# A fused float32 model on one core: the last layer's output laid out with tokens down the partitions

## The diff under test

In the last layer the down projection makes the hidden activations stationary and lets the weights move, so that its result has tokens down the partitions: four banks of 128 tokens by 512 features per half of the columns. `X` is turned to the same layout at the beginning of the layer, 8 turns of 4 transposes each on TensorE, copied out by ScalarE. ScalarE squares each block and sums it along its row in the same instruction; the reciprocal root is then one number per partition. The gain is loaded once as a row repeated over all partitions. The result is stored in eight pieces, one for each block of 128 tokens and half of the columns. The second group's short weight piece (2 tiles of rows) is taken first instead of last. Empty lines and the declarations of six new semaphores are left out of the diff.

```diff
@@ -356,6 +362,14 @@
+def splits(kt_all, first=4):
+    out = [(0, first)]
+    while sum(out[-1]) < kt_all:
+        out.append((sum(out[-1]), min(4, kt_all - sum(out[-1]))))
+    return out
 def plan_weights(io):
     plan = []
@@ -363,10 +377,10 @@
         src = w[r0:r0 + nk * P, c0:c0 + n].rearrange("(k p) n -> p k n", p=P)
         plan.append((name, [(slice(0, P), 0, nk, n, n, src)], True))
-    def linear(name, w, rows, c0, cols):
+    def linear(name, w, rows, c0, cols, split=None):
         for cg in range(0, cols, 512):
-            for r in range(0, rows, 512):
-                tiles(name, w, r, min(4, (rows - r) // P), c0 + cg, min(512, cols - cg))
+            for k0, nk in split or splits(rows // P):
+                tiles(name, w, k0 * P, nk, c0 + cg, min(512, cols - cg))
     w_in = io["dsa_w_in"][0]
     o2, o3 = Q_COLS + 2 * KV_COLS, Q_COLS + 2 * KV_COLS + IQ_COLS
@@ -406,7 +420,7 @@
                               w1[r:r + 512, u * D_FF2 + f * P:u * D_FF2 + f * P + 256]
                               .rearrange("(k p) n -> p k n", p=P)) for u in range(2)]
                     plan.append(("gu", parts, True))
-            linear("ffn_out", w2[g0 * P:(g0 + gn) * P, :], gn * P, 0, D)
+            linear("ffn_out", w2[g0 * P:(g0 + gn) * P, :], gn * P, 0, D, last_splits(gn) if tag == "2" else None)
     ffn("1")
     wm = io["w_mix_in_2"][0]
     plan.append(("gates", [(slice(0, P), 1024, KT, 16, 16, wm[:, 3072:3088].rearrange("(k p) n -> p k n", p=P))], True))
@@ -419,6 +433,11 @@
     linear("mix_out", io["w_mix_out_2"][0], D, 0, D)
     ffn("2")
     return plan
+def last_splits(kt_all):
+    return splits(kt_all, kt_all % 4 or 4)
 def piece_size(piece):
@@ -533,7 +552,8 @@
     return i, k.Wh[i % 2], k.Wl[i % 2]
-def linear_tensor(k, stage, name, kt_all, groups, xh, xl, x_signal, x_event, freed_by, after_strip=None, after_piece=None):
+def linear_tensor(k, stage, name, kt_all, groups, xh, xl, x_signal, x_event, freed_by, after_strip=None, after_piece=None,
+                  after_tile=None):
     pe, s, strips, n_pieces = k.pe, k.s, 0, 0
     for cg in range(groups):
@@ -547,6 +567,8 @@
                         pe.wait_ge(*x_signal.at(x_event(kt)))
                     w = slice((kt - k0) * 512 + o * P, (kt - k0) * 512 + o * P + P)
                     mm = mm3(pe, outs[o][:, :], wh[:, w], wl[:, w], xh[:, kt, :], xl[:, kt, :], kt == 0, kt == kt_all - 1)
+                    if after_tile and o == 0 and cg == 0:
+                        after_tile(kt)
                 events = [(stage, 4 * cg + o)] if k0 + nk == kt_all else []
                 if o == 3:
                     events += [("piece", i), (stage, "x", cg, k0)]
@@ -755,36 +777,6 @@
     cut_lo(k, 0)
     for j in range(KT):
         add_square(k, k.pool, k.s.ssq_pool, "dsa", j)
-def store_tensor(k, x_event):
-    pe, s = k.pe, k.s
-    for t in range(NB):
-        for half in range(2):
-            out = take(k, ("x_out", t, half), s.x, ("out", t, half))
-            for jj in range(4):
-                j = half * 4 + jj
-                pe.wait_ge(*s.x.at(x_event(j)))
-                mm = pe.transpose(out[:, jj * P:(jj + 1) * P], k.X[:, j, t * P:(t + 1) * P], k.c("ident"))
-            mm.then_inc(*s.turned.tick(("x_out", t, half)))
-def store_vector(k):
-    for t in range(NB):
-        for half in range(2):
-            k.dve.wait_ge(*k.s.turned.at(("x_out", t, half)))
-            k.dve.tensor_copy(k.xout[:, t, half * 512:half * 512 + 512],
-                              k.bank["x_out", t, half][:, :]).then_inc(*k.s.x.tick(("out", t, half)))
-def store_sync(k):
-    for t in range(NB):
-        k.sp.wait_ge(*k.s.x.at(("out", t, 1)))
-        k.sp.dma_start(k.io["out"][0][t * P:(t + 1) * P, :], k.xout[:, t, :]).then_inc(*k.s.stored.tick(t))
-    k.sp.wait_ge(*k.s.stored.at(NB - 1))
@@ -1336,6 +1328,12 @@
 def ffn_memory(k, tag, ctx):
     k.Fh, k.Fl = k.sb(f"f_hi{tag}", [P, NF[0], T], F32R, ctx), k.sb(f"f_lo{tag}", [P, NF[0], T], F32R, ctx)
     k.Y = k.sb(f"f_out{tag}", [P, KT, T], F32, ctx)
+    if tag == "2":
+        by_tokens = lambda ap: ap.rearrange("p k t -> p (k t)").rearrange("p (b d) -> p b d", b=NB)
+        k.x_by_tok, k.YT = by_tokens(k.Y[:, :, :]), by_tokens(k.X[:, :, :])
+        k.last_gain = k.sb("last_gain", [P, D], F32, ctx)
+        k.last_sums, k.last_stat = k.sb("last_sums", [P, 2, NB], F32, ctx), k.sb("last_stat", [P, NB], F32, ctx)
 def gate_of(o):
@@ -1345,6 +1343,17 @@
 def ffn_tensor(k, tag):
     s, stage = k.s, f"ffn{tag}"
+    def turn_x(j):
+        out = take(k, ("x_tok", j), s.x_tok, j)
+        k.pe.wait_ge(*s.x.at(("mixpost", j)))
+        for t in range(NB):
+            mm = k.pe.transpose(out[:, t * P:t * P + P], k.X[:, j, t * P:t * P + P], k.c("ident"))
+        mm.then_inc(*s.turned.tick(("x_tok", j)))
+    def turn_first(kt):
+        if kt < 4:
+            turn_x(kt)
     def rstd(n):
         if n == 1:
@@ -1352,6 +1361,8 @@
                 rstd_sum_tensor(k, stage, s.ssq, (s.rstd, "final_of_normed"), True)
             else:
                 rstd_sum_tensor(k, stage, s.ssq_pool)
+        if tag == "2" and 4 <= n < KT:
+            turn_x(n)
         if n == 2 and tag == "1":
             rstd_spread_tensor(k, stage, s.x, ("final", KT - 1))
         if n == 3:
@@ -1363,10 +1374,106 @@
             return (s.up_used if part else s.up_scaled), (tag, g, f)
         linear_tensor(k, ("gu", tag, g), "gu", KT, nu // 2, k.Hh, k.Hl, s.h_lo, lambda kt: (stage, kt), freed_by,
-                      None if g else rstd)
+                      None if g else rstd, after_tile=turn_first if tag == "2" and not g else None)
+        if tag == "2":
+            out_tokens_tensor(k, g, nu)
+            continue
         linear_tensor(k, ("f_out", tag, g), "ffn_out", nu, 2, k.Fh, k.Fl, s.u_lo, lambda kt: (tag, g, kt),
                       lambda o: (s.f_out, (tag, g, o)))
-    post_norm_tensor(k, "post" + tag)
+    if tag == "1":
+        post_norm_tensor(k, "post" + tag)
+def out_tokens_tensor(k, g, nu):
+    pe, s = k.pe, k.s
+    for cg in range(2):
+        outs = [take(k, ("f_tok", g, cg, t), s.f_out, ("2", g, cg, t), keep=True) for t in range(NB)]
+        for k0, nk in last_splits(nu):
+            i, wh, wl = take_weights(k, "ffn_out")
+            for t in range(NB):
+                ts = slice(t * P, t * P + P)
+                for kt in range(k0, k0 + nk):
+                    if cg == 0 and t == 0:
+                        pe.wait_ge(*s.u_lo.at(("2", g, kt)))
+                    w = slice((kt - k0) * T, (kt - k0) * T + T)
+                    mm = mm3(pe, outs[t][:, :], k.Fh[:, kt, ts], k.Fl[:, kt, ts], wh[:, w], wl[:, w], kt == 0, kt == nu - 1)
+                events = [("f_tok", g, cg, t)] if k0 + nk == nu else []
+                if t == NB - 1:
+                    events += [("piece", i), (("f_out", "2", g), "x", cg, k0)]
+                if events:
+                    mm.then_inc(*s.linear.tick(*events))
+                if k0 + nk == nu:
+                    k.bank.give(("f_tok", g, cg, t))
+def last_halves(cg):
+    return slice(cg * T, cg * T + T)
+def out_tokens_vector(k, g, nu):
+    dve, s = k.dve, k.s
+    if g == 0:
+        dve.wait_ge(*s.gain_loaded.at("gain"))
+        dve.tensor_scalar(k.last_gain[:, :], k.last_gain[:, :], 0.5, None, ALU.mult).then_inc(*s.gained.tick("gain"))
+        dve.wait_ge(*s.x_tok.at(KT - 1))
+        dve.wait_ge(*s.squared.at(("ffn2", KT - 1, 0)))
+    else:
+        dve.wait_ge(*s.gained.at("gain"))
+    for cg in range(2):
+        cs = last_halves(cg)
+        for t in range(NB):
+            y, b = k.YT[:, t, cs], k.bank["f_tok", g, cg, t][:, :]
+            dve.wait_ge(*s.linear.at(("f_tok", g, cg, t)))
+            if g == 0:
+                dve.tensor_copy(y, b).then_inc(*s.f_out.tick(("2", 0, cg, t)))
+                continue
+            dve.wait_ge(*s.f_out.at(("2", 0, cg, t)))
+            dve.tensor_tensor(y, y, b, ALU.add).then_inc(*s.f_out.tick(("2", 1, cg, t)))
+            dve.wait_ge(*s.f_out.at(("2", 1, cg, t)))
+            if cg == 0:
+                dve.wait_ge(*s.squared.at(("last", cg, t)))
+                dve.tensor_tensor(y, y, k.last_gain[:, cs], ALU.mult).then_inc(*s.gained.tick((cg, t)))
+                continue
+            yg, sums, stat = k.scratch[t % 2][:, :], k.last_sums, k.last_stat[:, t:t + 1]
+            dve.tensor_tensor(yg, y, k.last_gain[:, cs], ALU.mult).then_inc(*s.gained.tick((cg, t)))
+            dve.wait_ge(*s.squared.at(("last", 1, t)))
+            dve.tensor_tensor(stat, sums[:, 0, t:t + 1], sums[:, 1, t:t + 1], ALU.add).then_inc(*s.last_rstd.tick(("sum", t)))
+            dve.wait_ge(*s.last_root.at(t))
+            dve.reciprocal(stat, stat).then_inc(*s.last_rstd.tick(("inverse", t)))
+            dve.wait_ge(*s.last_rstd.at(("inverse", t)))
+            dve.wait_ge(*s.gained.at((1, t)))
+            for half, src in ((1, yg), (0, k.YT[:, t, last_halves(0)])):
```

(73 more changed lines are left out.)

## The program it belongs to

```python
def rmsnorm(x, g):
    x32 = x.astype(jnp.float32)
    y = x32 * lax.rsqrt(jnp.mean(x32 * x32, axis=-1, keepdims=True) + EPS)
    return (y * g.astype(jnp.float32)).astype(x.dtype)

def swiglu(x, w_in, w_out):
    gate, up = jnp.split(x @ w_in, 2, axis=-1)
    return (jax.nn.silu(gate) * up) @ w_out
...
        h = swiglu(rmsnorm(x, norm_ffn2_pre[l]), w_ffn2_in[l], w_ffn2_out[l])
        x = x + FFN_RESIDUAL_SCALE * rmsnorm(h, norm_ffn2_post[l])
    return x
```

## The kernel as it stood

| | |
|---|---|
| median of three executions | 2692.11 us (2687.97 to 2695.17) |
| profiled execution | 2690.41 us, span 2689.1 us |
| TensorE busy | 2466.3 us, 92% of the span |
| VectorE, ScalarE, GpSimd busy | 1018.6, 841.9, 1064.8 us |
| chain that ended last | TensorE 80%, VectorE 10%, ScalarE 4% |
| high cut of a weight piece of 2048 columns, ScalarE | 1.88 us |
| low cut of the same piece, GpSimd | 4.54 us |
| a pass over 128 x 512, ScalarE and VectorE | 0.63 and 0.69 us |

### Profiler output for the unedited kernel

One profiled execution on the slowest core, in us unless ns is written; L12 is line 12 of the kernel. 1 busy time (PEld: TensorE's weight loads), 2 busy tenths in 40 slices (PEclk: granted clock), 3 DMA queues, 4 the chain that ended last, 5 costly groups with the idle time before them and its releaser, 6 DMA issues.

```text
span 2689.1 us, 29853 instructions
## 1 busy us (share of the span) xinstructions
PE 2466.3 (92%) x12002; PEld 1922.9 (72%) x12002; DVE 1018.6 (38%) x1664; ACT 841.9 (31%) x1239; POOL 1064.8 (40%) x592
## 2 busy tenths in 40 slices
PE   7989999998997689989999989999969986999997
PEld 5666788886565466657888868888857765788885
DVE  3674420224742576354203232202254554321224
ACT  3344431332232233333313332312232352322221
POOL 5577444443232443124444433444334313344431
PEclk9999999998998699989999999999979978899998
DMA  4210223224121222122322222333222202133320
GB/s 148 63 32 23 88 95 104 100 94 151 47 65 59 46 46 48 34 94 81 105 97 94 94 80 83 104 94 94 65 77 96 84 1 78 52 105 95 94 94 32
DMA packets 166913, 210.79 MB, mean 78 GB/s; under 512 B 30517, under 2 KB 97546, under 8 KB 166442
## 3 DMA queue, kind: packets, MB, share of 16 engines
q1 hardware_dynamic: 165520, 205.91, 24.3%
q10 hardware_dynamic: 1258, 2.98, 0.4%
HBM read 199.69 MB, written 9.97 MB: 78 GB/s over the span
## 4 chain that ended last, share of the span: by engine, by line
PE 80%; DVE 10%; ACT 4%; issue 3%; POOL 2%; DMA 1%; SPq 0%; ACTq 0%; DVEq 0%; POOLq 0%
PE bank L520 23%; PE bank L522 22%; PE bank L521 22%; DVE h_lo L617 1%; PE bank L1912 1%; DVE score L914 1%; POOL prob L1036 1%; PE bank L1966 1%; DVE top L911 1%; DVE ssq L649 1%; ACT scratch L634 1%; DVE scratch L1506 1%; PE bank L2656 1%; PE bank L690 1%; DVE diag L681 1%
## 5 line engine op out<-in xcount | busy, mean ns | idle before, releaser
L503 POOL TENSOR_TENSOR w_lo<-raw,w_hi 128x2048 fp32r<-128x2048 f32 (+2 forms) x174 | 789.6, 4539 | 1270.9 <-ACT w_hi L472 1270.9
L520 PE MATMUL bank<-h_hi,w_lo 128*128 128x512 f32 x1832 | 736.2, 402 | 53.7 <-DVE h_lo L617 34.6
L522 PE MATMUL bank<-h_hi,w_hi 128*128 128x512 f32 x1832 | 722.5, 394 | 0.0
L521 PE MATMUL bank<-h_lo,w_hi 128*128 128x512 f32 x1832 | 722.3, 394 | 0.0
L472 ACT ACTIVATE w_hi<-raw 128x2048 fp32r<-128x2048 f32 (+2 forms) x174 | 327.1, 1881 | 793.0 <-PE bank L522 793.0
L520 PEld LDWEIGHTS bank<-h_hi,w_lo 128*128 128x128 f32 x1832 | 349.4, 191 | 162.3 <-issue 40.6
L521 PEld LDWEIGHTS bank<-h_lo,w_hi 128*128 128x128 f32 x1832 | 350.0, 191 | 74.6 <-issue 3.8
L522 PEld LDWEIGHTS bank<-h_hi,w_hi 128*128 128x128 f32 x1832 | 349.3, 191 | 74.3
L520 PE MATMUL bank<-u_hi,w_lo 128*128 128x512 f32 x512 | 199.2, 389 | 0.0
L522 PE MATMUL bank<-u_hi,w_hi 128*128 128x512 f32 x512 | 199.2, 389 | 0.0
L521 PE MATMUL bank<-u_lo,w_hi 128*128 128x512 f32 x512 | 199.2, 389 | 0.0
(11 more groups left out here) (391 smaller groups left out, 2998.4 us busy)
## 6 DMA issues: line engine op xcount, KB each, us to landing
raw<-in_w_ffn_in SPq DMA_DIRECT2D x88, 512.0 KB, 4.7
raw<-in_mlp_w_up SPq DMA_DIRECT2D x32, 1024.0 KB, 5.5
raw<-in_mlp_w_down SPq DMA_DIRECT2D x32, 1024.0 KB, 5.0
raw<-in_w_ffn_out SPq DMA_DIRECT2D x20, 1024.0 KB, 5.0
raw<-in_rwkv_w_rkv SPq DMA_DIRECT2D x12, 1024.0 KB, 5.0
raw<-in_w_mix_in SPq DMA_DIRECT2D x12, 1024.0 KB, 5.1
raw<-in_dsa_w_in SPq DMA_DIRECT2D x8, 1024.0 KB, 5.3
raw<-in_dsa_w_o SPq DMA_DIRECT2D x8, 512.0 KB, 6.2
```

The lines of the kernel that those rows point to most:

```text
L503: pool.tensor_tensor(k.Wl[w][:, 0:n], raw[:, 0:n], k.Wh[w][:, 0:n], ALU.subtract).then_inc(*s.w_lo.tick(i))
L520: pe.matmul(out, wl, xh, start=first, stop=False)
L521: pe.matmul(out, wh, xl, start=False, stop=False)
L522: return pe.matmul(out, wh, xh, start=False, stop=last)
```

## On the chip

About level: a run takes 0.47% less time than it did.

The changed kernel took 2679.86 us (median of six executions, 2678.59 to 2681.33) where the kernel before took 2691.34 (six, 2687.01 to 2696.16): the ratio is 0.9953 with a 95% interval from 0.9938 to 0.9968, so it is faster by 0.5%. A few executions were far slower (one in experiment 4 took 3597.53 us at a granted clock of 0.64); the ratios leave them out. The profiled execution has a span of 2677.7 us against 2689.1.

What follows compares the result with a forecast made beforehand. TensorE was taken to bound the last layer's stretch, followed by a tail in which it hardly works. Terms: -18.5 (tail) + 4 (turns of x) + 3.7 (short piece) = -10.8 us, giving 2681 us, range 2674 to 2688.

Steps and rivals of the forecast that it cites:

- The tail: Behind the last matmul: 29.3 us replaced by queued per-block rounds and a last store, 10.8 us; 18.5 us saved.
- The turns of x at the layer's beginning: Last layer's start: 32 transposes take 6.2 us, half where TensorE waits anyway; with a bank held, 4 us given back.
- The short piece in front: Second group's down projection: next piece's cut outlasts the short piece, a 2.5 us wait per half; 3.7 us more.
- The strongest way to a slower kernel: Layer's beginning at lower clock, some 6 us, and rounds of 5 us, 5 more: about 2692 us; same 0.27, slower 0.05.

Runs made afterwards that it cites:

- experiment 4: Changed kernel with the high cut of the second half's second piece issued ahead of the first half's squares on ScalarE, second group's down projection; ratio 0.9955 to the kernel before.

## Looking back

### Why the prediction came out as it did

The main cause of the 11.5 us gained is the end of the kernel. Behind the last matmul there had been 29.4 us in which TensorE hardly worked: a sum of squares over partitions and its spread, eight pairs of passes over x, transposes, copies and stores. With tokens down the partitions there are 9.4 us. A run in which the four token blocks finish together, within 2 us of the last matmul, had a tail of 15.5 us: 13.9 of the 20 us are work that has gone from there, 6.1 are blocks that now run under the matmuls.

The prediction said 2681 us, and 2679.86 was measured; it said that the tail would lose 18.5 us, and that 7.7 would be given back. The direction and the total held, the total by luck: two terms were mis-sized by 3.4 and 3.3 us, in opposite directions, and happened to cancel.

- *The tail: about 3.8 us per block on VectorE and ScalarE in turn, the rounds queueing, one table load, 2.8 us for the last store, -18.5 in all.* Right in its mechanism. A round took 3.52 us, the first one 4.6 with the table load of 1.28, the store 2.1 behind its last pass; VectorE ended 7.3 us behind the last matmul (forecast 8), and the tail lost 20.0. The table page of the Trainium skill (ScalarE: Activation LUTs, section Table sets) says that tables are loaded as sets, cheap functions such as a copy being in every one; the trace agrees, as one load ahead of the first root served four roots and the three squares that followed.
- *The turns of x at the layer's beginning: 4 us.* This term was mis-sized: from the layer's first matmul to the down projection the changed kernel took 0.6 us more than before in one profile and 2.1 in another. The wait for the bank that the norm's spread holds was there, 5.1 us before the fourth turn. What the prediction left out is what the turns do to the clock. The early ones fill gaps in which TensorE waits for operands; in the stretch up to the spread it was granted 0.73 of full speed instead of 0.62 (0.68 in the other profile), and that stretch became shorter (25.4 us, or 26.9 in the other profile, after 27.4). With all turns moved behind later strips, out of these gaps, the clock there was 0.62 and the stretch 27.4 us again, and the whole beginning took 154.0 us instead of 148.6 or 150.1. A turn that stands between running matmuls costs 0.66 to 0.75 us with the small waits beside it (2.64 us for four, 6.0 for eight), close to the 0.76 of its four transposes at the 0.19 us each that was forecast. So the error lies in the first four turns: beside four turns at that price, the 4 us leave some 0.9 for these and their wait, and the stretch that holds them became 2.0 or 0.5 us shorter.
- *The short piece in front: one wait of 2.5 us in each half where one of 1.4 stood, +3.7* (by these figures 3.6). The waits were right, 2.6 and 2.6 us. The size was not: 7.0 us in the profile beside the timing, 5.5 in a second one. Behind a wait of 2.6 us TensorE sometimes runs at the lower of its two levels for six to eight matmuls, 0.43 us apart instead of 0.23, which costs about 1.4 us each time: behind both waits in the first profile, behind one in the second, behind none in the run with the late turns, whose waits were the same. The Trainium skill (TensorE: Matmul & The Clock Gate, Part 1) says that throttled is the default state, which activity releases, and that the number of slow matmuls differs between runs of one kernel; the trace agrees with both: behind the 3.7 us wait ahead of the layer the first matmuls start 0.43 us apart and later ones 0.23, and the same wait on the short piece had slow matmuls behind it in one profile of the changed kernel and none in the other. The lower clock followed only some of the 2.6 us waits, and it followed none of the five waits of 1.4 to 1.5 us in these profiles.
- *The order of the pieces as such.* The prediction counted only what it costs. With the short piece put back to the end, the down projection took 57.8 us instead of 63.0 and the tail 13.5 instead of 9.4, since the blocks then finish 1.36 instead of 2.7 us apart: in time (2677.8 against 2679.9 us, intervals that overlap) nearly even.

The strongest way to a slower kernel, the lower clock held through two more strips and rounds of 5 us, did not come: rounds kept to 3.52 us once GpSimd's cuts were over, and the clock rose earlier, not later (full for good from 17.4 or 20.5 us behind the layer's first matmul on, where it had been from 24.2).

Two things stay open. Why the clock falls behind one wait of 2.6 us and not behind another like it, no run shows. And with the turns moved to later strips the trace shows 2.4 us more from the layer's first matmul to the end than in the changed kernel, but the timed median (2678.9 us) is no higher; executions of one kernel differ by as much ahead of this layer, so the timing does not show that price.

### What to carry to other kernels

Where a kernel ends in a normalisation over the dimension that lies on the partitions, compute the last product with that dimension along the rows: sum, root and scaling become per-partition work that starts block by block, and the chain of sum, spread, scaling and transposes behind the last matmul goes. Put small TensorE work into gaps in which that engine waits for operands, where it may be free or better than free through the clock, and not between running matmuls; here the traces show that difference and the timed medians do not. When pieces of unequal size are reordered, compare each piece's length with the time that the next piece's preparation takes, and price a wait on TensorE above its own length (here 2.6 us of wait cost 2.6 or about 4).

### What the runs showed of the hardware

- ScalarE's square with a sum along the row is two instructions: 0.63 us for the pass and 0.18 us for reading out the sum; next to the same pass without the sum (0.63) it is 0.1 us more on the chain, since the read-out starts 0.54 us after the pass began.
- A VectorE multiplication of two SBUF operands, 0.69 us alone, took 4.2 and 4.5 us when it began while GpSimd ran a low cut of 4.57 us, and ended 0.55 us behind it. In the first profile of the changed kernel the same holds for all 51 VectorE additions, subtractions and multiplications of two 128 x 512 operands in SBUF that began under a low cut: each ended 0.55 us behind it, while those with one operand in PSUM kept to 0.69 us under a cut. The Trainium skill (SBUF — State Buffer, section SBUF: two separate sides) describes the pair of ports that VectorE and GpSimd share as locked for a whole instruction; these rows agree.
- The lower clock behind a wait of TensorE of 2.6 us varies between executions of one kernel: with the short piece in front, two profiles of the changed kernel show it behind two waits and behind one. Over five profiles of this kernel and its variants there are nine such waits, with slow matmuls behind five of them. Behind the same two waits it cost 2.9 us, 1.4 us or, with the turns of x moved, nothing.
- Transposes between matmuls went with an earlier rise of TensorE's clock. In the five profiles with the early turns it first rose within the third turn, about 7 us behind the layer's first matmul; in the two without them, whose matmuls up to there start at the same times, at 13.7 us.
